# Two-block transformer on one core: block 1's mixer with its attention heads between the slabs of w_in, its rotation on VectorE, and three weight units prepared ahead of each expert

## The chip, the core and the metric

The kernel runs on one core of one Trainium2 chip. The metric is the time of one execution in microseconds (us) on the device. TensorE multiplies, VectorE and ScalarE work elementwise, GpSimd is a fourth engine, and SyncE issues most DMA transfers. In the profile they are PE (its weight loads PEld), DVE, ACT, POOL and SP.

## What is computed

The input x has 256 rows of 1024. Block 1 has two layers, each a mixer and a feed-forward part; block 2 has two layers with another mixer, the first with a dense and the second with an eight-expert feed-forward part. All weights are float32. The part that the change rebuilds is the mixer of block 1:

```python
proj = rms_norm(x, norm1_g) @ w_in          # 1024 x 3600
mq, mk, mv, mo, mi, mf, aq, ak, av = jnp.split(proj, ...)
qk = silu(centred_depthwise_conv(concat([mq, mk]), conv_w))       # 5 taps
h  = mlstm(q, k, v, gates) + flip(mlstm(flipped))                 # 4 heads of 128, both directions
hm = h * rsqrt(mean(h * h) + eps)                                 # by head
y_m = hm * head_norm_g * sigmoid(mo)
o_a = dilated_attention(rope(aq), rope(ak), av)                   # 8 heads of 64
x = x + concat([y_m, o_a]) @ w_out
```

The attention joins three dilated windows: a key is counted once for each window in which a query sees it, so a score's exponential is weighted by a count of 0 to 3. Every large product is made of three passes in a faster float32 format (float32r in the program): each operand is split into a high part and the rest, and high x high, rest x high and high x rest are added.

## The kernel before

**Weights.** All weights come as a stream of 499 units of 1 MB (128x2048), in the order in which they are used. SyncE loads a unit into a `raw` buffer when PE has used the unit that held it (`w_used`); ScalarE rounds it into `w_hi` (`high`, L636), VectorE subtracts to make `w_lo` (`low`, L919), and PE multiplies. A unit has 4 slabs of 128 rows by 512 columns. A slab is 6 matmuls in block 1 (3 passes for each of 2 groups of 128 tokens) and 3 in an expert. A column chunk of w_in is 8 slabs, two units, into a pair of PSUM banks; there are 7 chunks. Block 1 has 5 `raw` buffers and 4 `w_hi`, the experts 7 and 6.

**Order.** Every engine runs its own list of instructions, written by hand in the order of the source; what it needs of others it waits for by semaphores, and nothing behind a waiting instruction starts. `low(n)` and `high(n)` in these lists mean: make units up to the n-th of the layer now. So the place of `low`, of an eviction and of a head's steps in VectorE's list is the schedule.

**Mixer of block 1.** The chunks come in the order mq, mk, mv, aq, ak, av, mo (the loop over `c`, L1286 and following for VectorE, L728 and following for ScalarE, `product` and `after_w_in` for PE). An eviction of a chunk takes one token group on ScalarE and the other on VectorE. While the chunks run, VectorE makes the gates (`mlstm_gates`), the five taps (L1343, L1345), and after chunks 3 to 6 PE makes the decay matrices (`weights`, L1806 to L1811: a selector and a mask product twice each, both in plain float32), which ScalarE turns into exponentials. GpSimd rotates queries and keys (`rotary`, L548 to L553) once aq and ak are evicted. Before slab 4 of the last chunk PE turns the rotated rows (`turn_heads`), and VectorE copies them out into `aq_t` and `kz`. After the last chunk the heads follow without a weight product between them: `scores` and `mix` for the four mLSTM heads, then for each attention head `logits` (with the logarithm of the count as a mask, L1910), VectorE's maximum, ScalarE's exponential (L765), `turn_p` (L1924), VectorE's copy `turned` (L1430), and `attend` (L1932). Last come the normalised rows `y`, turned in two halves (L1700), the two column chunks of w_out (8 slabs each), the sum into x (L1051), and the feed-forward part.

**Experts.** The last expert units of a step are the 14 of the down projection; at the end of an expert PE gathers the rows of the next one (`gather`, L1723) and scatters the result (`scatter`, L2119). Two units of the next expert are made ahead (`LEAD = 2`). The end of an expert on VectorE reads:

```python
low(28 + 14)
low_four(xe_hi[:, 0, :], xe_lo[:, 0, :])
low(EXPERT_UNITS + 1)
low_y(1)
low_four(xe_hi[:, 1, :], xe_lo[:, 1, :])
low(EXPERT_UNITS + 2)
add(1)
```

`low_y(1)` makes the low part of the second half of the expert's result; PE's `scatter(1)` waits for it.

Of the kernel before, what the change touches and what calls it, by code (L numbers as in the profile page):

```python
# [18 lines left out]
F32 = mybir.dt.float32  # L19
# [7 lines left out]
P = 128  # L27
S = 256
# [18 lines left out]
BIG = 1e30  # L47

# [12 lines left out]
LEAD = 2  # L61
# [114 lines left out]
for _n, _w in (("ident", P), ("lnc", TT * S), ("dmask", 2 * P), ("cos", TT * 32), ("sin", TT * 32),  # L176
               ("sel", MH * P), ("causal", P), ("reset", 2 * S), ("iota", NE)):
    CONST[_n] = (_at, _w)
    _at += _w
# [12 lines left out]
def constants():  # L192
# [14 lines left out]

    put("lnc", np.where(count > 0, np.log(np.maximum(count, 1)) * AD ** 0.5, -BIG))
    after = i[:, None] > i[None, :]
    put("dmask", np.stack([np.where(after, BIG, 0), np.where(after.T, BIG, 0)], 1))  # L210
# [9 lines left out]
    return c  # L220


# [4 lines left out]
    "pool_step": (3, 0, 0, 0, 0),  # L227
# [5 lines left out]
    "hi_made": (50, 63, 42, 42, 0),  # L233
    "t_hi": (28, 37, 9, 9, 0),
    "gw_high": (1, 2, 0, 0, 0),
    "act_step": (4, 10, 0, 0, 1),
# [11 lines left out]
    "dve_step": (47, 84, 0, 0, 8),  # L248
# [9 lines left out]
    "num_read": (1, 0, 0, 0, 0),  # L258
    "amax_made": (8, 0, 0, 0, 0),
    "pts_made": (8, 0, 0, 0, 0),  # L260
    "rows_ready": (2, 12, 0, 0, 0),
# [36 lines left out]
def program(nc, t, debug=()):  # L298

    with ExitStack() as ctx:  # L300
# [26 lines left out]
        for i in range(LO_SLOTS[0]):  # L327
# [9 lines left out]
        const = take("const", [P, N_CONST])  # L337
        pc1 = take("pc1", [P, N_PC1])
# [32 lines left out]
                    ("pt", [P, 2, 384]))  # L371
        wexp_at = o
        o += 2 * 384
        assert o <= rows, (o, rows)
        qk, v, mo, g16, aqk, art, av = *a.values(), *b1.values()
        ct, aq_t, kz, pt = b2.values()
# [51 lines left out]
        def mixed(d, tt, h):  # L428

            if h < 3:  # L430
                return bank[2 * d + tt][:, h * (MD + 1):(h + 1) * (MD + 1)]
            i = 2 * d + tt
            return bank[7][:, i * (MD + 1):(i + 1) * (MD + 1)] if i < 3 else bank[5][:, 0:MD + 1]
# [5 lines left out]
        ident = cst("ident")  # L439

# [36 lines left out]
        def _(sp):  # L477
            me = Place(raised)

            def load(first, step, k):  # L480
                unit = step * UNITS[me.body] + (first + k)
# [26 lines left out]

            for k in range(LEAD):
                load(first + UNITS[1], NE, k)  # L510
            sp.wait_ge(s.busiest_known.sem, 1)
            with sp.If(sp.value_load(busiest[0:1, 0:1], min_val=0, max_val=S) > P):
                with sp.Fori(0, NE) as expert:
                    me.enter(3, expert)
                    for k in range(LEAD, UNITS[3] + LEAD):
                        load(first + UNITS[1], expert, k)
# [7 lines left out]
        def _(pool):  # L524
# [14 lines left out]
            def rotary():  # L539

                for tt in range(TT):
                    src = aqk[:, tt, :].rearrange("p (h two c) -> p h two c", two=2, c=32)
                    dst = art[:, tt, :].rearrange("p (h two c) -> p h two c", two=2, c=32)
                    cos = cst("cos")[:, tt * 32:tt * 32 + 32].unsqueeze(1).to_broadcast([P, 16, 32])
                    sin = cst("sin")[:, tt * 32:tt * 32 + 32].unsqueeze(1).to_broadcast([P, 16, 32])

                    tmp = rot_tmp
                    pool.tensor_tensor(dst[:, :, 0], src[:, :, 0], cos, ALU.mult)  # L548
                    pool.tensor_tensor(dst[:, :, 1], src[:, :, 0], sin, ALU.mult)
                    pool.tensor_tensor(tmp[:, 0], src[:, :, 1], sin, ALU.mult)  # L550
                    link(pool.tensor_tensor(tmp[:, 1], src[:, :, 1], cos, ALU.mult))
                    pool.tensor_tensor(dst[:, :, 0], dst[:, :, 0], tmp[:, 0], ALU.subtract)
                    last = pool.tensor_tensor(dst[:, :, 1], dst[:, :, 1], tmp[:, 1], ALU.add)  # L553
                    if tt < TT - 1:
                        link(last)
                    else:
                        last.then_inc(*me.up(s.rotated))

# [1685 lines left out]
```

## Time and profile before

| | us |
|---|---|
| median of 3 runs (2250.3 to 2252.67) | 2252.2 |
| the profiled execution, its own time | 2253.08 |
| its span, first to last instruction | 2251.4 |
| PE busy in the span | 2121.0 (94%) |
| VectorE busy | 1625.2 (72%) |
| ScalarE busy | 1188.0 (53%) |
| GpSimd busy | 75.3 (3%) |
| share of the chain that ended last: PE, VectorE, ScalarE | 84%, 12%, 2% |

The profile is of one execution; a time of the trace is counted from the span's start. A busy PE is not PE at its full clock: the granted clock has two levels, 2.4 GHz (1.00) and 1.2 GHz (0.50), and a stretch between them is a mean. Durations of matmuls overlap, so the cost of one in a row of equals is the distance of two starts.

### The profile page before, as it was taken

The page shows a single profiled execution, that of the slowest core. Times are in us where ns is not written, and L with a number is a line of the kernel's source. Part 1 is how long each engine was busy: PE and PEld are TensorE (multiplying, and loading weights), DVE is VectorE, ACT ScalarE, POOL GpSimd, SP SyncE. Part 2 cuts the span into 40 slices and gives each one's busy share as a digit, 9 for nine tenths or more (in the row PEclk, how much of TensorE's full clock was granted, in tenths as well). Part 3 has the DMA queues.
Part 4 walks back from the last instruction along what each step waited for, and adds up shares of the span by engine and source line. Part 5 has one row for each costly group of instructions (what it writes and reads, how often), then busy time and mean ns, then how long its engine had stood idle before and what let it go on. Part 6 is the DMA issues. An engine that isn't in the chain of part 4 may idle for free.

```text
span 2251.4 us, 24364 instructions
## 1 busy us (share of the span) xinstructions
PE 2121.0 (94%) x9880; PEld 1750.8 (78%) x9880; DVE 1625.2 (72%) x1554; ACT 1188.0 (53%) x1002; POOL 75.3 (3%) x78
## 2 busy tenths in 40 slices
PE   7988999998999897999887999999999999999996
PEld 6777888767788676888676888888888888888885
DVE  5775554676655476555475898889888888988897
ACT  4434543433543253443342776767676767767674
POOL 0300000030100101000100000000000000000000
PEclk9989999999999998999997999999999999999998
DMA  6313555430555343555334989989898989999894
GB/s 228 131 38 122 180 187 187 150 107 25 194 187 187 131 168 128 187 187 187 131 112 150 360 331 374 371 321 372 336 371 340 363 332 375 337 368 371 336 368 176
DMA packets 75077, 534.81 MB, mean 238 GB/s; under 512 B 8512, under 2 KB 8672, under 8 KB 10832
## 3 DMA queue, kind: packets, MB, share of 16 engines
q1 hardware_dynamic: 72688, 525.43, 62.7%
q0 software_dynamic: 2272, 7.76, 1.0%
q8 instruction: 81, 1.33, 0.2%
q14 instruction: 36, 0.29, 0.0%
HBM read 532.11 MB, written 1.05 MB: 237 GB/s over the span
## 4 chain that ended last, share of the span: by engine, by line
PE 84%; DVE 12%; ACT 2%; issue 1%; DMA 0%; DVEq 0%; SPq 0%; ACTq 0%
PE bank L2086 13%; PE bank L2088 13%; PE bank L2087 13%; PE bank L1681 12%; PE bank L1682 12%; PE bank L1683 12%; DVE w_lo L919 4%; PE bank L1700 2%; PE bank L1723 2%; PE bank L1709 1%; ACT w_hi L636 1%; DVE conv L1345 1%; PE bank L1932 1%; PE bank L1908 1%; PE bank L1910 1%
## 5 line engine op out<-in xcount | busy, mean ns | idle before, releaser
L919 DVE TENSOR_TENSOR w_lo<-raw,w_hi 128x2048 fp32r<-128x2048 f32 x499 | 1124.7, 2296 | 220.2 <-ACT w_hi L636 220.1
L636 ACT ACTIVATE w_hi<-raw 128x2048 fp32r<-128x2048 f32 x499 | 925.6, 1910 | 107.0 <-PE bank L1683 95.5
L1681 PE MATMUL bank<-w_hi,x_hi 128*128 128x512 f32 x944 | 381.6, 404 | 29.0 <-DVE x_lo L957 15.4
L1682 PE MATMUL bank<-w_hi,x_lo 128*128 128x512 f32 x944 | 375.0, 397 | 0.0
L1683 PE MATMUL bank<-w_lo,x_hi 128*128 128x512 f32 x944 | 375.0, 397 | 0.0
L2086 PE MATMUL bank<-w_hi,xe_hi 128*128 128x512 f32 x896 | 354.6, 396 | 6.9 <-DVE w_lo L919 6.9
L2088 PE MATMUL bank<-w_lo,xe_hi 128*128 128x512 f32 x896 | 349.6, 390 | 0.0
L2087 PE MATMUL bank<-w_hi,xe_lo 128*128 128x512 f32 x896 | 348.9, 389 | 0.0
L1681 PEld LDWEIGHTS bank<-w_hi,x_hi 128*128 128x128 f32 x944 | 182.5, 193 | 70.4 <-issue 33.0
L1683 PEld LDWEIGHTS bank<-w_lo,x_hi 128*128 128x128 f32 x944 | 181.6, 192 | 39.5
L1682 PEld LDWEIGHTS bank<-w_hi,x_lo 128*128 128x128 f32 x944 | 182.2, 193 | 36.2
L2086 PEld LDWEIGHTS bank<-w_hi,xe_hi 128*128 128x128 f32 x896 | 168.3, 188 | 44.5 <-issue 11.5
L2088 PEld LDWEIGHTS bank<-w_lo,xe_hi 128*128 128x128 f32 x896 | 168.2, 188 | 35.9
L2087 PEld LDWEIGHTS bank<-w_hi,xe_lo 128*128 128x128 f32 x896 | 168.4, 188 | 33.4
L2086 PE MATMUL bank<-w_hi,he_hi 128*128 128x512 f32 x448 | 176.6, 394 | 0.0
L2088 PE MATMUL bank<-w_lo,he_hi 128*128 128x512 f32 x448 | 174.6, 390 | 0.0
L2087 PE MATMUL bank<-w_hi,he_lo 128*128 128x512 f32 x448 | 174.4, 389 | 0.0
L1681 PE MATMUL bank<-w_hi,h_hi 128*128 128x512 f32 x344 | 134.5, 391 | 0.0
L1683 PE MATMUL bank<-w_lo,h_hi 128*128 128x512 f32 x344 | 133.9, 389 | 0.0
L1682 PE MATMUL bank<-w_hi,h_lo 128*128 128x512 f32 x344 | 133.8, 389 | 0.0
L2088 PEld LDWEIGHTS bank<-w_lo,he_hi 128*128 128x128 f32 x448 | 84.1, 188 | 17.8
L2087 PEld LDWEIGHTS bank<-w_hi,he_lo 128*128 128x128 f32 x448 | 84.2, 188 | 16.8
(305 smaller groups left out, 1832.8 us busy)
## 6 DMA issues: line engine op xcount, KB each, us to landing
raw<-in_weights SPq DMA_DIRECT2D x499, 1024.0 KB, 6.2
const<-in_const POOLq DMA_DIRECT2D x1, 1028.0 KB, 6.0
x<-in_x SPq DMA_DIRECT2D x2, 512.0 KB, 5.6
gb<-in_ln_mix_g POOLq DMA_DIRECT2D x2, 512.0 KB, 3.8
gb<-in_ln_mix_b POOLq DMA_DIRECT2D x2, 512.0 KB, 5.2
gb<-in_ln_ffn_g POOLq DMA_DIRECT2D x2, 512.0 KB, 3.7
gb<-in_ln_ffn_b POOLq DMA_DIRECT2D x2, 512.0 KB, 4.8
out_x<-x SPq DMA_DIRECT2D x1, 1024.0 KB, 3.9
```

Of the source, the lines that this page charges most:

```text
L636: act.activation(w_hi[splits.slot(body, step, k)][:, :], raw[slot][:, :], ACT.Copy).then_inc(*me.up(s.hi_made))
L919: dve.tensor_tensor(w_lo[slot][:, :], raw[slot][:, :], w_hi[high][:, :].bitcast(F32), ALU.subtract)\
L1345: op = dve.scalar_tensor_tensor(out=conv[:, blk, :], in0=ct[:, blk, j:j + S], scalar=w, in1=conv[:, blk, :], op0=ALU.mult, op1=ALU.add)
L1681: pe.matmul(out, hi[:, kt, rows], w_hi[high][:, cols], start=kt == 0, stop=False)
L1682: pe.matmul(out, lo[:, kt, rows], w_hi[high][:, cols], start=False, stop=False)
L1683: mm = pe.matmul(out, hi[:, kt, rows], w_lo[low][:, cols], start=False, stop=kt == kts - 1)
L1700: op = pe.transpose(bank[4 + slot][:, o:o + P], src(2 * i + j, tt), ident)
L1709: op = pe.transpose(b[:, j * P:(j + 1) * P], src(j), ident)
L1723: op = pe.matmul(b[:, j * P:(j + 1) * P], x[:, tt, cols], sel[:, tt, :], start=tt == 0, stop=tt == TT - 1)
L2086: pe.matmul(out, hi[:, kt // 4, rows], w_hi[high][:, cols], start=kt == 0, stop=False)
L2087: pe.matmul(out, lo[:, kt // 4, rows], w_hi[high][:, cols], start=False, stop=False)
L2088: mm = pe.matmul(out, hi[:, kt // 4, rows], w_lo[low][:, cols], start=False, stop=kt == kts - 1)
```

## The change

The chunks of w_in come in the order aq, ak, mq, mk, av, mv, mo (`W_IN`; SyncE loads the same units in that order). VectorE rotates queries and keys itself, in two halves between other work. PE makes all eight decay matrices between the slabs of chunk 5 (av), and the eight attention heads between the slabs of chunks 6 and 7; VectorE's taps, maxima and copies are dealt out among them. The masks of logits and decays are products in float32r with a large finite number (`FAR`) instead of plain float32, and the count is multiplied into the exponential when VectorE copies it (`turned`). w_out begins with the attention half of its rows while the mLSTM half is being normalised. Around the experts `LEAD` is 3, so three units are made ahead of every expert but the last pass.

```diff
+LEAD, LAST_LEAD = 3, 2
+W_IN = (3, 4, 0, 1, 5, 2, 6)
+LAYER1_ORDER = [2 * c + i for c in W_IN for i in range(2)] + [15, 17, 14, 16] + list(range(18, UNITS[0]))
...
@@ gpsimd
+                    pool.dma_start(masks_in[:, :], t["const"][:, N_CONST:]).then_inc(s.masks_landed.sem, 16)
...
-                pool.wait_ge(const_landed, 32)
-                rotary()
@@ scalar
+                high(7)
+                softplus(gabs[:, :, :])
+                high(8)
+                if layer == 0:
+                    act.wait_ge(s.masks_landed.sem, 16)
+                    act.activation(masks_r[:, :], masks_in[:, :], ACT.Copy).then_inc(s.masks_made.sem, 1)
+                evict(qk[:, 0, 0:512])
...
@@ scalar, an expert
-                high(28 + 14)
+                high(EXPERT_UNITS + 2)
 
                 high_four(xe_hi[:, 0, :])
                 high(EXPERT_UNITS + LEAD)
@@ vector
+                low(7)
+                mlstm_gates_in()
+                dve.wait_ge(const_landed, 32)
+                for r in out_read:
+                    dve.wait_ge(r, pairs.done(0, layer, 1))
+                rotary(0)
+                low(8)
+                rotary(1)
+                evict(qk[:, 1, 0:512])
+
+                mlstm_gates()
...
+                turned(0)
+                peak(1)
+                low(13)
+                taps(0, 3)
+                turned(1)
+                peak(2)
+                taps(0, 4)
+                taps(1, 0)
+                turned(2)
+                peak(3)
+                low(14)
...
+                low(18)
+                low_t(x_hi, x_lo, 4, 2, PC1["gout"])
...
@@ vector, an expert
-                low(28 + 14)
+                low(EXPERT_UNITS + 2)
                 low_four(xe_hi[:, 0, :], xe_lo[:, 0, :])
-                low(EXPERT_UNITS + 1)
+                low(EXPERT_UNITS + LEAD)
                 low_y(1)
                 low_four(xe_hi[:, 1, :], xe_lo[:, 1, :])
-                low(EXPERT_UNITS + 2)
                 add(1)
@@ tensor
-                pe.matmul(b[:, o:o + P], ident, mask, start=False, stop=True)
+                pe.matmul(b[:, o:o + P], ident_r, mask, start=False, stop=True)
...
+            def inside_w_in(c, kt):
...
+                if (c, kt) == (3, 2):
+                    chunk_read(2)
+                    turn(rows_of(qk), 2)
...
+                if c == 4:
+                    weights(kt)
+                if c >= 5:
+                    h = (c - 5) * 4 + kt // 2
+                    if kt % 2 == 0:
+                        turn_p(h)
+                        if h + 1 < AH:
+                            logits(h + 1)
+                    else:
+                        attend(h)
...
+                for c in range(2):
+                    out_rows(c, True, 12)
+                pe.wait_ge(*me.at(s.rows_ready, 2))
+                turn(rows_of(y), 2)
+                out_rows(0, False, 14)
+                out_rows(1, False, 14, lambda: turn_added(0))
```

**VectorE, third chunk.** Before, between the eviction of the second chunk and that of the third, VectorE has the gates and two units (L919 is a unit, L1321 an eviction; the names are the tiles written and read):

```order
L1321 TENSOR_SCALAR qk<-bank,small 128x512
L1069 TENSOR_SCALAR gi<-bank,pc_63 4x256
...
L1072 SCALAR_TENSOR_TENSOR gabs<-gz 4x512
L1076 SCALAR_TENSOR_TENSOR gz<-gz,gabs 4x512
...
L1088 TENSOR_TENSOR gm<-gcum,gmax 4x512
L919 TENSOR_TENSOR w_lo_171<-raw_164,w_hi_56 128x2048
L919 TENSOR_TENSOR w_lo_172<-raw_165,w_hi_57 128x2048
L1321 TENSOR_SCALAR v<-bank,small 128x4x128
```

And in the change (L962 is a unit, L1340 an eviction, L1351 to L1356 the rotation):

```order
L1115 SCALAR_TENSOR_TENSOR gabs<-gz 4x512
L1351 TENSOR_TENSOR art<-aqk,const 128x16x32
L1352 TENSOR_TENSOR art<-aqk,const 128x16x32
...
L1356 TENSOR_TENSOR art<-art,kz 128x16x32
L962 TENSOR_TENSOR w_lo_174<-raw_167,w_hi_57 128x2048
L1351 TENSOR_TENSOR art<-aqk,const 128x16x32
...
L1356 TENSOR_TENSOR art<-art,kz 128x16x32
L1340 TENSOR_SCALAR qk<-bank,small 128x512
L1122 SCALAR_TENSOR_TENSOR gz<-gz,gabs 4x512
```

The rotation, twelve instructions with a unit in the middle, now stands ahead of the third eviction, and the second part of the gates has moved behind it.

**VectorE, the end of an expert.** Before (L1629 is `low_y`, L1198 `low_four`, L1622 `add`):

```order
L919 TENSOR_TENSOR w_lo_170<-raw_163,w_hi_54 128x2048
L1198 TENSOR_TENSOR xe_lo<-bank,xe_hi 128x512
L919 TENSOR_TENSOR w_lo_171<-raw_164,w_hi_55 128x2048
L1629 TENSOR_TENSOR y_lo_154<-bank,y_hi 128x512
L1198 TENSOR_TENSOR xe_lo<-bank,xe_hi 128x512
L919 TENSOR_TENSOR w_lo_172<-raw_165,w_hi_56 128x2048
L1622 SCALAR_TENSOR_TENSOR acc<-bank,gates,acc 128x512 x2
```

And in the change (L1752 `low_y`, L1244 `low_four`, L1745 `add`):

```order
L962 TENSOR_TENSOR w_lo_172<-raw_165,w_hi_54 128x2048
L962 TENSOR_TENSOR w_lo_173<-raw_166,w_hi_55 128x2048
L962 TENSOR_TENSOR w_lo_174<-raw_167,w_hi_56 128x2048
L1244 TENSOR_TENSOR xe_lo<-bank,xe_hi 128x512
L962 TENSOR_TENSOR w_lo_175<-raw_168,w_hi_57 128x2048
L1752 TENSOR_TENSOR y_lo_156<-bank,y_hi 128x512
L1244 TENSOR_TENSOR xe_lo<-bank,xe_hi 128x512
L1745 SCALAR_TENSOR_TENSOR acc<-bank,gates,acc 128x512 x2
```

In both the first row is the expert's own last unit. Before, one unit of the next expert stood ahead of `low_y`; now all three do. ScalarE's list is changed alike: the third unit's `w_hi` stands ahead of the high part of the same result.

**PE, a head among the slabs.** In the change, chunk 6 reads like this from the fourth head on (L1790 to L1792 are a slab's passes, 6 rows to a slab, L1992 `turn_p`, L1976 and L1978 `logits`, L2004 `attend`):

```order
L1992 MATMUL bank<-const,pa 128x128 x4
L1976 MATMUL bank<-kz,aq_t 128x256
L1978 MATMUL bank<-masks_r 128x256
L1976 MATMUL bank<-kz,aq_t 128x256
L1978 MATMUL bank<-masks_r 128x256
L1790 MATMUL bank<-w_hi_57,x_hi 128x512
...
L1792 MATMUL bank<-w_lo_173,x_hi 128x512
L2004 MATMUL bank<-av,pts 128x65 x4
L1790 MATMUL bank<-w_hi_57,x_hi 128x512
```

Before, `turn_p`, `logits` and `attend` of consecutive heads followed each other with no slab between them.

## Rows read from the trace of the kernel before

**Rows 1.** Busy time of each mixer of block 1, up to w_up's second chunk
```profile
core 0: us, PE busy (x) PEld busy (x) DVE busy (x) ACT busy (x) POOL busy (x), PEclk, DMA share, GB/s
15.35:216.68 201.33, 185.17 (x885) 150.29 (x885) 137.45 (x221) 79.09 (x100) 24.16 (x21) 0.94 0.31 113
388.20:588.82 200.62, 183.63 (x893) 148.76 (x892) 136.75 (x222) 78.47 (x102) 25.70 (x24) 0.95 0.31 107
```

**Rows 2.** PE's longest wait in the first mixer: total us, times, longest
```profile
PE bank L1700 <- DVE aq_t L1308: 6.9, 1, 6.9
```

**Rows 3.** Timeline of PE: start, us, operation, tiles, shape, count, idle before
```profile
25.69 0.39 PE L1683 MATMUL bank<-w_lo,x_hi 128*128 128x512 f32 x1
25.92 0.28 PE L1738 MATMUL bank<-x_hi,gw_hi 128*16 128x256 f32 x1
26.04 0.28 PE L1739 MATMUL bank<-x_lo,gw_hi 128*16 128x256 f32 x1
...
90.71 0.49 PE L1808 MATMUL bank<-const 128*128 128x128 f32 x2
91.13 0.48 PE L1810 MATMUL bank<-gmax,const 4*128 4x128 f32 x2
...
167.97 0.61 PE L1924 MATMUL bank<-const,pa 128*128 128x128 f32 x4
168.42 0.60 PE L1908 MATMUL bank<-kz,aq_t 128*128 128x256 f32 x2
168.85 0.59 PE L1910 MATMUL bank<-const 128*128 128x256 f32 x2
169.28 0.59 PE L1908 MATMUL bank<-kz,aq_t 128*128 128x256 f32 x2
```

**Rows 4.** Busy time in stretches of the first mixer; the clock is PEclk
```profile
69.03:90.08 21.05, 21.05 (x81) 16.15 (x80) 13.18 (x24) 7.14 (x9) 0.00 (x0) 0.76 0.28 100
...
118.00:134.00 16.00, 12.11 (x46) 9.34 (x46) 8.20 (x13) 4.94 (x6) 0.00 (x0) 0.75 0.19 58
144.00:178.00 34.00, 28.27 (x188) 25.21 (x187) 26.99 (x71) 11.27 (x24) 0.00 (x0) 1.00 0.01 1
```

**Rows 5.** Timeline of VectorE, ScalarE and PE around the third chunk
```profile
45.92 0.68 DVE L1072 SCALAR_TENSOR_TENSOR gabs<-gz 4x512 f32<-4x512 f32 x1
...
48.57 0.63 ACT L680 ACTIVATE gabs<-gabs 4x512 f32<-4x512 f32 x1
...
54.96 1.03 PE L1700 MATMUL bank<-const,qk 128*128 128x128 f32 x8
```

**Rows 6.** VectorE by line (mean ns), and its taps without and with GpSimd's rotation
```profile
L1398 DVE TENSOR_TENSOR hm<-hm,sq 128x512 f32<-128x512 f32 x4 | 2.6, 682 | 0.0
...
78.87 6.80 DVE L1345 SCALAR_TENSOR_TENSOR conv<-ct,pc,conv 128x256 f32<-128x256 f32 x16
...
104.49 11.69 DVE L1345 SCALAR_TENSOR_TENSOR conv<-ct,pc,conv 128x256 f32<-128x256 f32 x16
```

**Rows 7.** Timeline of the end of expert 1, and PE's waits for units over the experts
```profile
1346.70 0.33 SPq L486 DMA_DIRECT2D raw<-in_weights  x1
...
1351.22 0.33 SPq L486 DMA_DIRECT2D raw<-in_weights  x1
...
1351.54 1.92 ACT L636 ACTIVATE w_hi<-raw 128x2048 fp32r<-128x2048 f32 x1 [0.64 <-DMA raw<-in_weights]
1356.67 0.60 ACT L894 ACTIVATE y_hi<-bank 128x512 fp32r<-128x512 f32 x1 [3.21 <-PE bank L2088]
...
1357.30 0.69 DVE L1629 TENSOR_TENSOR y_lo<-bank,y_hi 128x512 fp32r<-128x512 f32 x1 [4.07 <-ACT y_hi L894]
...
1358.17 0.48 PE L2119 MATMUL bank<-y_hi,sel_t 128*128 128x512 f32 x1
...
PE bank L2086 <- DVE w_lo L919: 6.9, 7, 1.0
...
2232.60 2.28 DVE L919 TENSOR_TENSOR w_lo<-raw,w_hi 128x2048 fp32r<-128x2048 f32 x1
```

More of the change, by code:

```diff
@@ L47 @@
 BIG = 1e30
+FAR = 2.0 ** 100
 LO_SLOTS = (5, 5, 7, 7, 7)
@@ L537, in _ @@
             pool.memset(ones[:, :], 1.0).then_inc(s.ones_set.sem, 1)
[L539 to L557, printed above, removed]
-            rot_tmp = kz[:, 0:4, :].rearrange("p a (b c) -> p (a b) c", c=32).rearrange(
-                "p (two h) c -> p two h c", two=2)
             for layer in range(DEPTH):
@@ new lines, in _ @@
+                low(10)
+                evict(qk[:, 1, 512:1024])
+                low(11)
+                dve.wait_ge(*me.next(s.am_full))
+                dve.tensor_copy(small[:, 64:96], bank[7][:, 0:32]).then_inc(*me.up(s.am_made))
+                channels(1)
+                dve.wait_ge(t_read, tbanks.done(0, layer, 7))
+                for i in range(2):
+                    b = tbank()
+                    dve.tensor_copy(aq_t[:, 2 * i:2 * i + 2, :].rearrange("p a b -> p (a b)"), b[:, :]).then_inc(t_read, 1)
@@ new lines, in _ @@
+                dve.wait_ge(*me.at(s.hm_made, 1))
+                for r in out_read:
+                    dve.wait_ge(r, pairs.done(0, layer, 6))
+                for tt in range(TT):
+                    dve.tensor_tensor(y[:, tt, 0:512], hm[:, tt, :], mo[:, tt, :], ALU.mult)
+                low(17)
+                dve.wait_ge(*me.next(s.hm_squared))
+                dve.tensor_scalar(small[:, 0:TT * MH], small[:, 32:32 + TT * MH], 1.0 / P, EPS, ALU.mult, ALU.add)\
+                    .then_inc(*me.up(s.rs_in))
@@ L1655, in _, with slab_rows, product @@
             me = Place(raised)
-            def product(hi, lo, kts, chunks, group=None, per_chunk=None, before={}):
+            def slab_rows(hi, lo, place, pair, first, last):
+                k, j = divmod(me.slab, SLABS)
+                high, low = splits.slot(me.body, me.step, k), units.slot(me.body, me.step, k)
+                if j == 0:
+                    pe.wait_ge(lo_made, units.done(me.body, me.step, k))
+                for tt in range(TT):
+                    out = bank[2 * pair + tt][:, :]
+                    rows = slice(tt * P, (tt + 1) * P)
+                    cols = slice(j * NW, (j + 1) * NW)
+                    pe.matmul(out, hi[:, place, rows], w_hi[high][:, cols], start=first, stop=False)
+                    pe.matmul(out, lo[:, place, rows], w_hi[high][:, cols], start=False, stop=False)
+                    mm = pe.matmul(out, hi[:, place, rows], w_lo[low][:, cols], start=False, stop=last)
+                if j == SLABS - 1:
+                    mm.then_inc(w_used, 1)
+                me.slab += 1
+            def product(hi, lo, kts, chunks, group=None, per_chunk=None, before={}, between=None):
                 for c in range(chunks):
@@ L1936, in _ @@
-                logits(0)
-                logits(1)
-                for h in range(AH):
-                    turn_p(h)
-                    if h + 2 < AH:
-                        logits(h + 2)
-                    attend(h)
-                product(x_hi, x_lo, KT, 2, 12, before=turn_rows(y, normalised))
-                before = turn_rows(x, added(7))
+                product(x_hi, x_lo, KT, 7, 0, before={} if layer == 0 else {(0, 2): lambda: turn_x(1)}, between=inside_w_in)
+                scores(3)
@@ new lines, in turn_added @@
+                def turn_added(half):
+                    for r in out_read:
+                        pe.wait_ge(r, pairs.done(0, layer, 7 + half))
+                    turn(rows_of(x, half * 512), 2)
+                for c in range(2):
[4 more added lines that the diff above has]
+                out_rows(1, False, 14, lambda: turn_added(0))
+                me.chunk += 2
```

766 lines of the change are left out of this document (421 added, 345 removed).

## The prediction

> **What bounds the kernel now.** I read the page first: PE is busy for 94% of the span and makes 84% of the chain that ended last, so a change counts by what it does to PE: its work, its waits and its clock. Then the busy time of the stretch that the change rebuilds. From the first slab of w_in to w_up's second chunk, the first layer takes 201.3 us, the second 200.6; PE idles 16.1 and 17.0 of them, and the granted clock is 0.94 and 0.95 [rows 1]. The clock has two levels, so 0.94 means that 12% of the stretch, 24 us, ran at 1.2 GHz and cost some 12 us; in the second layer 10. Third, the waits: the longest is PE's for the copies of the turned rows, 6.9 us, once [rows 2]. VectorE is busy for 137 us of 201: beside PE, but not far below it. Last the timeline of PE for the price of each kind of product [rows 3], and the end of an expert [rows 7].
>
> **Work that PE loses.** A float32 mask of 256 columns takes 0.43 us from start to start (168.85 to 169.28), a float32r product of 256 columns 0.12 (25.92 to 26.04) [rows 3]. The logits have two such masks a head, 16 a layer: 16 x 0.31 = 5.0 us. A float32 mask of 128 columns in the decay matrices takes 0.42 (90.71 to 91.13), as much as one of 256. What 128 columns cost in float32r no row shows. The four transposes of 128 columns, from 167.97 to 168.42, take 0.11 each; above, nothing may be won, as 128 and 256 cost alike there; below, half of the 0.12. I take 0.11, the row of the same shape: 16 x 0.31 = 5.0. Together 10 us a layer, 5 to 11.
> The Trainium skill (TensorE: Matmul & The Clock Gate, Part 1) says that back-to-back matmuls start N / 2.4 GHz plus about 2.5 ns apart, 56 ns at 128 columns; with it the masks would give 0.9 us a layer more, or 1.7 in all. The row's 0.42 for 128 columns, as much as for 256, shows that the columns alone don't set the price in this mix, so I stay with the rows.
>
> **Waits and clock that go.** All 16.1 and 17.0 us of idle lie in steps that the change rebuilds: the wait for the copies, the numerators ahead of the first heads, the last heads, the low parts of turned rows. I remove them and put the new ones below in their place. The clock: of the 12 us lost, about 2 are the kernel's first matmuls and stay; the gate products and masks from 69 to 90 ran at 0.76, the stretch around the longest wait, 118 to 134, at 0.75 [rows 4], 8 us at 1.2 GHz, of which half fell into the wait itself: a new wait of that kind costs about 2. I leave 5 lost in the first layer and 4 in the second: 7 and 6 won.
>
> **What VectorE takes on.** A 128x512 operation between two SBUF tiles takes 0.68 us alone, 0.62 in a row [rows 6]; twelve a layer are 7.5 us. GpSimd's rotation goes, and with it what it did to VectorE: sixteen taps took 6.8 us without it and 11.7 beside it [rows 6]. So VectorE gains about as much as it pays, and its total is no reason against the change; the place of the rotation is. Follow the third chunk of the first layer. Today the gates' absolute values are made at 46.6 (45.92 + 0.68) [rows 5]. In the change one more unit stands ahead of them, 1.9 us on ScalarE and, after it, 2.2 on VectorE [rows 7], and some handing over: 51.0. Then the first half of the rotation, 3.8: to 54.9. The next unit waits for ScalarE, which has its softplus first: 2.6 us (46.6 to 49.2, by the end of the last row of it [rows 5]) from 51.0, then 1.9 for the unit: 55.6; VectorE's part 57.8; second half of the rotation 61.6; only then VectorE's half of the third chunk's eviction, 62.4. PE ends that chunk at 55.0 [rows 5], does two slabs of the fourth (12 matmuls of 0.23 [rows 3], 2.7) and then waits at the turn of these rows from 57.7 to 62.4: **4.7 us a layer**, new.
> In chunks 6 and 7 a head costs PE 0.45 (turn) + 1.1 (logits, two float32 products of 0.43 and two of 0.12) + 0.9 (attend, eight small matmuls at the 0.11 of the transposes) + 2 x 1.37 (slabs) = 5.2 us. VectorE has 1.6 for the head itself and, dealt out, four units (9), seven groups of four taps (1.7 each by the 6.8 for sixteen, 11 with a cheaper first), two evictions, the normalising and part of the mLSTM products (10): 30 over eight heads, so 5.4 a head against 5.2, and some more where `scores` come in between. PE will wait in places: about 1 us at the fifth and sixth head and 1 for handing over. At w_out's second half one unit (2.2) stands ahead of the low part of the turned rows: 2.1. The turn of x's second half needs the last sum, behind another unit of which part is hidden: 1.3. w_up's second chunk needs a unit that ScalarE starts only after the scale r, and r comes some 7 us after that sum while the first chunk has 8 to 9 us left, too few for r and a unit of 1.9 + 2.2: 1.5 to be safe. Sum of new waits: 4.7 + 2 + 2.1 + 1.3 + 1.5 = 11.6, between 8 (no lag at the heads) and 25 (a microsecond and a half at each head).
> A layer: 10 + 16.1 + 7 - 11.6 = 21.5, and 10 + 17.0 + 6 - 11.6 = 21.4 in the second: **43 us less**.
>
> **Costed at nothing.** The masks' transfer of 0.4 MB rides on GpSimd's queue, whose packets take 1.0% of the page's span; the copy on ScalarE (below 1 us) falls into PE's wait for VectorE, else it would cost itself. The units keep size and number, in another order. The squares move to ScalarE, 3 us beside 11 us of w_out; without that cover 3 a layer.
>
> **The experts.** PE waits 1.0 us for the third unit at each of seven transitions, 6.9 in all [rows 7]; three units ahead take that away. But what stands ahead of `low_y` now? The third unit is issued at 1351.22; the second, issued at 1346.70, kept ScalarE waiting until 1351.54, 4.8 later [rows 7]: so the third lands at about 1356.0, 0.7 before the result is there (1356.67). ScalarE takes it first, to 1357.9; VectorE's part lasts 2.2, to 1360.1; then `low_y`, 0.7: 1360.8 instead of 1358.0. PE's scatter starts at 1358.17 today and would wait until then: 2.7. A transition is 2.7 - 1.0 = 1.7 longer, and some of these idle stretches will leave the clock at 1.2 GHz for a while: I add 0.5. Seven times 2.2 is 15. After the last expert only two units are ahead and none stands between `low_four` and `add`: 2.2 less (the unit at 2232.60 [rows 7]). **13 us more**; bounds: 9 less (all of 6.9 and 2.2 won) and 24 more (a transfer that lands 2 us late each time).
>
> **Sum.** The profiled execution took 2253.1 us: - 43 + 13 gives 2223; the median of the runs is 0.9 below it: **2222 us**.
>
> **The rivals.**
> The lead pays: third units land early enough that nothing waits for them, the experts get 9 faster instead of 13 slower, 2222 - 22 = 2200. For it: the wait of 6.9 is real. Against: the unit can't be issued before PE has used an earlier one of the down projection, and the issue at 1351.22 is that. Chance 0.15.
> VectorE falls behind at the heads: it is at 5.4 us a head with no slack, and `turned` stands behind a unit and taps, up to 3.9 us. Each head then costs PE 1 to 2 us more; 16 heads, 16 to 32: about 2243. Against: 137 busy us before held 11 of contention that goes. Chance 0.13.
> The clock turns it round: small float32 products and waits between slabs keep PE at 1.2 GHz in chunks 5 to 7. These hold about 69 us of PE work a layer; each 10% of it at the lower level costs 7 us, so from 22% on the change is slower; with all of chunk 5 so, 2 x 26, it is 2274. For it: 69 to 90, gate products and masks, ran at 0.76 [rows 4]. Against: 144 to 178, nothing but small products, at 1.00 [rows 4]. Chance 0.04.
> The Trainium skill (TensorE: Matmul & The Clock Gate, Part 1, "A second HAM failure mode") tells of a kernel whose small idle gaps between groups of matmuls made the clock go up and down; that is this rival, and the clock of 1.00 from 144 to 178 speaks against it.
>
> **How the numbers follow.** My case has 0.68. Its own bounds, 5 on the masks, 8 to 25 on the new waits and 24 on the experts, give 2210 to 2240; the range reaches to the first rival below and the second above: 2198 to 2244. A measurement of this kernel can tell about 0.2% from no change, 4.5 us. Within that lies only the worse part of the second rival, 0.04; slower is the third and its neighbourhood, 0.05; faster 0.91.
>
> **What would show it.** On PE, a wait of about 4.7 for VectorE's `qk` inside the fourth chunk, in each layer; waits for `pts` of below 1 us; float32r masks of 128 columns at 0.11 from start to start; w_up's second chunk some 22 us earlier in each layer; at seven transitions a wait of `scatter` for `y_lo` of about 2.7 in place of the 1.0 for a unit. It is wrong if the wait in the fourth chunk is under 2 us, if heads wait over 1 us each, if the clock in chunks 5 to 7 is below 0.9, or if the scatter does not wait.

## The result and the profile after

The change takes **2235.6 us** in the median of 7 runs (2229.4 to 2243.1), the kernel before 2252.2 (2247.9 to 2253.3): a ratio of 0.9937, with a 95% interval of 0.9917 to 0.9957. That is 16.6 us less by the medians and 14 by the ratio, where 30 were forecast. The profiled execution took 2239.86, with a span of 2237.8. Its runs lie 14 us apart, those of before 5.

Where the time went shows at once in the two mixers, from the first slab of w_in to w_up's second chunk (the windows of the change, columns as in [rows 1]):

```profile
core 0: us, PE busy (x) PEld busy (x) DVE busy (x) ACT busy (x) POOL busy (x), PEclk, DMA share, GB/s
15.36:198.12 182.76, 172.82 (x852) 140.38 (x853) 131.12 (x237) 80.06 (x116) 4.71 (x10) 0.96 0.36 128
...
369.62:559.90 190.28, 180.31 (x862) 145.37 (x861) 130.59 (x238) 78.86 (x117) 5.75 (x12) 0.92 0.32 114
```

The first layer is 18.6 us shorter than in [rows 1], the second only 10.3, and the same work runs at 0.96 in one and at 0.92 in the other. The next windows cut each layer into the fourth chunk, the fifth, and the sixth and seventh together:

```profile
54.44:76.85 22.41, 17.57 (x80) 14.17 (x78) 18.25 (x22) 8.85 (x8) 1.80 (x1) 0.85 0.35 123
76.85:106.09 29.24, 29.24 (x132) 21.22 (x133) 16.44 (x31) 10.41 (x23) 0.00 (x0) 0.94 0.16 54
106.09:155.29 49.20, 49.18 (x299) 42.88 (x297) 40.74 (x97) 25.34 (x32) 0.00 (x0) 1.00 0.29 106
...
407.71:429.78 22.07, 17.23 (x79) 13.91 (x78) 18.66 (x22) 8.53 (x7) 1.80 (x1) 0.90 0.39 134
429.78:467.75 37.97, 37.97 (x131) 26.92 (x132) 16.13 (x31) 9.99 (x23) 0.00 (x0) 0.70 0.10 35
467.75:516.94 49.19, 49.16 (x299) 42.88 (x297) 40.73 (x97) 25.34 (x32) 0.00 (x0) 1.00 0.28 106
```

Read the fifth chunk, the one with the decay matrices: 29.24 us in the first layer, 37.97 in the second, in both without any idle time of PE, at 0.94 and 0.70. At 0.70, 60% of it, 23 us, ran at 1.2 GHz; 20 of them in one piece, from 431.25 to 451.25, where the granted clock reads 0.50. The sixth and seventh chunk, with the heads, agree to 0.01 us and ran at 1.00, with 0.03 us of waits.

The waits of PE, answering to [rows 2] and [rows 7] (total us, times, longest):

```profile
PE bank L2294 <- DVE y_lo L1752: 18.8, 7, 3.3
...
PE bank L1828 <- issue: 9.7, 2, 4.8
...
PE bank L1828 <- DVE x L1578: 2.3, 2, 1.1
```

The first is the scatter's wait for the low part of an expert's result, seven times 2.5 to 3.3; the second the turn in the fourth chunk, 4.84 in each layer. For it the profile names no releaser ("issue"), but VectorE's eviction into `qk`, which stands behind the rotation, ends just ahead of it, at 62.06 (61.32 + 0.74):

```profile
61.32 0.74 DVE L1340 TENSOR_SCALAR qk<-bank,small 128x512 f32<-128x512 f32 x1
...
62.16 1.09 PE L1828 MATMUL bank<-const,qk 128*128 128x128 f32 x4 [4.84 <-issue]
```

The end of an expert in the change:

```profile
1455.61 1.91 ACT L641 ACTIVATE w_hi<-raw 128x2048 fp32r<-128x2048 f32 x1 [2.15 <-DMA raw<-in_weights]
...
1457.43 0.58 ACT L937 ACTIVATE y_hi<-bank 128x512 fp32r<-128x512 f32 x1
1457.56 2.29 DVE L962 TENSOR_TENSOR w_lo<-raw,w_hi 128x2048 fp32r<-128x2048 f32 x1 [1.65 <-ACT w_hi L641]
...
1459.77 0.68 DVE L1752 TENSOR_TENSOR y_lo<-bank,y_hi 128x512 fp32r<-128x512 f32 x1
...
1460.51 0.50 PE L2294 MATMUL bank<-y_hi,sel_t 128*128 128x512 f32 x1 [2.66 <-DVE y_lo L1752]
```

ScalarE waits for the third unit's transfer, makes its high part, and only then the high part of the result; VectorE the same; PE's scatter comes last. From the first scatter, 28.3 us earlier than before, to the end, 13.6 earlier, the experts cost 14.7 (925.9 us, before 911.2).

So the waits came as forecast, the experts too, and the clock did not. Two theories went into the first runs: the missing time is the clock in the fifth chunk; or it is the experts, whose third unit may land late in some runs.

### The profile page after: what moved, and what is told of

Read it like the earlier page. It is cut to its first block, busy times and chain, and to the rows that moved or that the text cites. A ratio compares the mean times of both kernels' runs of the same rounds, so it can differ in the third digit from the quotient of the medians.

```text
span 2237.8 us, 24286 instructions
## 1 busy us (share of the span) xinstructions
PE 2110.9 (94%) x9816; PEld 1744.1 (78%) x9816; DVE 1614.0 (72%) x1586; ACT 1188.3 (53%) x1033; POOL 34.3 (2%) x55
## 4 chain that ended last, share of the span: by engine, by line
PE 86%; DVE 7%; ACT 3%; DMA 2%; issue 2%; DVEq 0%; SPq 0%; ACTq 0%
PE bank L2261 13%; PE bank L2263 13%; PE bank L2262 13%; PE bank L1790 12%; PE bank L1792 12%; PE bank L1791 12%; PE bank L1828 2%; DMA raw<-in_weights 2%; DVE w_lo L962 2%; ACT w_hi L641 2%; PE bank L1837 1%; PE bank L1851 1%; PE bank L2004 1%; PE bank L1976 1%; PE bank L2198 1%
## 5 line engine op out<-in xcount | busy, mean ns | idle before, releaser
L962 DVE TENSOR_TENSOR w_lo<-raw,w_hi 128x2048 fp32r<-128x2048 f32 x499 | 1123.4, 2289 | 257.9 <-ACT w_hi L641 257.6
L1790 PE MATMUL bank<-w_hi,x_hi 128*128 128x512 f32 x944 | 384.8, 408 | 28.1 <-DVE x_lo L1000 12.3
L1792 PE MATMUL bank<-w_lo,x_hi 128*128 128x512 f32 x944 | 376.3, 399 | 0.0
L1790 PEld LDWEIGHTS bank<-w_hi,x_hi 128*128 128x128 f32 x944 | 182.7, 194 | 67.9 <-issue 28.1
L1792 PEld LDWEIGHTS bank<-w_lo,x_hi 128*128 128x128 f32 x944 | 182.2, 193 | 40.0
L1790 PE MATMUL bank<-w_hi,h_hi 128*128 128x512 f32 x344 | 134.5, 391 | 0.0
L1792 PE MATMUL bank<-w_lo,h_hi 128*128 128x512 f32 x344 | 133.9, 389 | 0.0
L921 ACT ACTIVATE sg_e<-bank 128x512 f32<-128x512 f32 x56 | 33.6, 599 | 132.1 <-PE bank L2263 132.1
```

The costliest lines, as they stand in the source:

```text
L921: act.activation(sg_e[:, :], b[:, :], ACT.Silu).then_inc(out_read[0], 1)
L962: dve.tensor_tensor(w_lo[slot][:, :], raw[slot][:, :], w_hi[high][:, :].bitcast(F32), ALU.subtract)\
L1790: pe.matmul(out, hi[:, place, rows], w_hi[high][:, cols], start=first, stop=False)
L1792: mm = pe.matmul(out, hi[:, place, rows], w_lo[low][:, cols], start=False, stop=last)
```

## The experiments

**The mixer alone.** Two units ahead of an expert, and its end as in the kernel before:

```diff
-LEAD, LAST_LEAD = 3, 2
+LEAD, LAST_LEAD = 2, 2
...
-                low(EXPERT_UNITS + 2)
+                low(28 + 14)
                 low_four(xe_hi[:, 0, :], xe_lo[:, 0, :])
-                low(EXPERT_UNITS + LEAD)
+                low(EXPERT_UNITS + 1)
                 low_y(1)
                 low_four(xe_hi[:, 1, :], xe_lo[:, 1, :])
+                low(EXPERT_UNITS + 2)
                 add(1)
```

> The change with two units ahead of an expert, as before it; the mixer stays. Clock theory (the missing 13 us are TensorE's clock in the fifth chunk of w_in, and the experts cost what the sum gave them, 14.7 us from the first scatter to the end in the profiled run): scatters wait for nothing, seven experts take 124.7 us each, and the time is 14 to 15 below the change, near 2221, with runs still some 10 us apart, since the clock falls or stays in the fifth chunk as before. Rival, the experts (the third unit lands late, in some runs by much, and that is the miss): the time falls by 20 or more, to 2213 or below, and the runs lie within 5 us of each other as they did before the change.

Measured: 2221.1 us, 0.9871 (0.9850 to 0.9892). The six runs make two groups, 2213 to 2217 with a mean clock of 0.973 and 0.974, and 2225 to 2226 with 0.969, some 10 us apart; the two fifth chunks above differ by 8.7. In its profile both fifth chunks were of the short kind:

```profile
78.35:107.63 29.28, 29.28 (x132) 21.12 (x133) 16.45 (x31) 10.42 (x23) 0.00 (x0) 0.94 0.16 53
431.03:460.21 29.18, 29.18 (x132) 21.10 (x133) 16.29 (x31) 10.35 (x23) 0.00 (x0) 0.94 0.16 52
```

The experts give back their 14.5 us (from the first scatter to the end it is 911.2 again, as before the change), and the spread stays: it belongs to the mixer. The rival fell.

**The result ahead of the third unit.** Three units ahead, but in another order on VectorE and, alike, on ScalarE:

```diff
                 low_four(xe_hi[:, 0, :], xe_lo[:, 0, :])
-                low(EXPERT_UNITS + LEAD)
                 low_y(1)
                 low_four(xe_hi[:, 1, :], xe_lo[:, 1, :])
+                low(EXPERT_UNITS + LEAD)
                 add(1)
```

> The change with the high and low part of an expert's result ahead of the third unit's, three units ahead as in the change. Clock theory: the scatter's waits of 2.5 to 3.3 us go, and with them the low clock behind them; experts take 123.7 us, the mixer is untouched: 2213 to 2216, 20 to 22 less. Rival, the experts: the third unit, now last, comes too late for the next expert and PE waits for it as it waited for a unit before, 1 us or more at each of seven transitions; 2220 or above.

Measured: 2212.8 us, 0.9816 (0.9797 to 0.9835); again two groups, 2204 to 2205 and 2213. The wait for `y_lo` is gone and no wait for a unit took its place. The median is 8.3 below the mixer alone, but it falls into the upper group here and between the groups there; group by group the distance is 11 to 12. From the first scatter to the end the profiled execution takes 899.7 us, 11.5 less than the mixer alone and 26.2 less than the change, where 20 to 22 were expected. So the lead is worth more than the 9 us of the first rival, once the result does not stand behind it.

**The third eviction ahead of the second half of the rotation.**

```diff
                 rotary(0)
+                evict(qk[:, 1, 0:512])
                 low(8)
                 rotary(1)
-                evict(qk[:, 1, 0:512])
```

> The change with VectorE's third eviction moved ahead of the second half of the rotation. Both theories: the wait of 4.84 us at the turn in the fourth chunk goes in both layers, 9.7 us, and the clock that was low right after it (62 to 66.5 us of the first layer) gives back 2 a layer: 13 to 14 less, 2222. Clock theory in its first form (the wait is what lets the clock fall again in the fifth chunk): the fifth chunk then runs at 1.00 in both layers, another 1.7 and 11.4 less in a run like the profiled one. Clock theory in its second form (the small products of the fifth chunk themselves let it fall): the fifth chunk still shows stretches at 0.5 in at least one layer, 0.70 to 0.95 on the mean.

Measured: 2226.0 us, 0.9898 (0.9881 to 0.9914), 9.6 less than the change. The fourth chunk has no wait and runs at 1.00, but the fifth, reached earlier, has new ones (PE's timeline, first layer):

```profile
72.90 1.06 PE L1828 MATMUL bank<-const,qk 128*128 128x128 f32 x8 [1.19 <-issue]
75.15 0.48 PE L1961 MATMUL bank<-gmax,const 4*128 4x256 f32 x1 [1.19 <-DVE small L1487]
```

The fourth eviction stands behind the tenth unit, and the copy of the decays' sums behind the eleventh. The fifth chunks ran at 0.90 and 0.89: taking the wait away did not keep the clock up. With new waits inside these chunks (2.4 us, 0.9 in the second layer) this run alone does not part waits from products. The padded selectors below do: there the wait of 4.84 us stays in each layer, and the fifth chunks run at 1.00 and 0.93. With that the first form of the clock theory fell.

**No selectors.** Each decay matrix leaves out the running maxima:

```diff
-                pe.matmul(b[:, 0:S], sel, gmax[:, d, :], start=True, stop=False)
...
-                pe.matmul(b[:, S:S + P], sel, gmax[:, d, q0:q0 + P], start=True, stop=False)
-                pe.matmul(b[:, S:S + P], ident_r, mask, start=False, stop=True).then_inc(*me.up(s.w_full))
+                pe.matmul(b[:, 0:S], ident_r, late, start=True, stop=True)
+                pe.matmul(b[:, S:S + P], ident_r, mask, start=True, stop=True).then_inc(*me.up(s.w_full))
```

> The change with the two selector products of each decay matrix left out, so the running maxima are missing in the decays (16 products a layer, plain float32 with 4 rows); a float32r mask of 256 columns stands in the place of the first pair. The work left out is about 1.0 us a matrix, 16 us for both layers. Clock theory, second form: with these products gone the fifth chunk runs at 1.00 in both layers, 13 us more in a run like the profiled one, so 27 to 30 less, and the runs lie close together. If something else lowers the clock there (the wait in the fourth chunk, the turned rows, the tiny products of the gates), the fifth chunk still has stretches at 0.5 and the time falls by some 16.

Measured: 2205.5 us (2204.1 to 2206.8), 30 less than the change, and for the first time all runs within 3 us. The fifth chunks took 19.0 and 19.9 us, at 1.00 and 0.91. The selector products are what lets the clock fall for long; the 0.91 of the second layer is a short fall that stays without them. They differ from the slabs and masks around them in two things: plain float32, and 4 rows. (Sixteen tiny products of the gates a layer, 4 by 4, have 4 rows too; they stand at the end of the fourth chunk and are kept.) Two runs part the two things.

**Selectors in float32r, still 4 rows.**

```diff
-                pe.matmul(b[:, 0:S], sel, gmax[:, d, :], start=True, stop=False)
+                pe.matmul(b[:, 0:S], sel, gmx_hi[:, d, :], start=True, stop=False)
+                pe.matmul(b[:, 0:S], sel, gmx_lo[:, d, :], start=False, stop=False)
...
```

> The change with each plain float32 selector product replaced by two float32r ones, of the high part of the running maxima and of the rest (the selector is 0 and 1, so nothing is lost); ScalarE makes the high part, VectorE the rest, 0.7 us each, while PE has slabs. A matrix costs about 0.7 us less: 11 us for both layers. Theory (the plain float32 selector products let the clock fall): the fifth chunk runs near 1.00 in both layers, 2 more in a run where the clock falls briefly and 13 in one where it falls for long; 2208 to 2216, and the runs lie within 4 us, as without the selectors. Rival (products with 4 rows let the clock fall in either format): the fifth chunk still has stretches at 0.5, the runs lie 8 us and more apart, 2220 to 2226 in the median.

Measured: 2222.9 us, 0.9873 (0.9859 to 0.9887), one of five runs at 2237.5, which is the profiled one:

```profile
77.78:109.73 31.95, 31.95 (x131) 24.31 (x132) 16.79 (x31) 10.66 (x23) 0.00 (x0) 0.79 0.16 53
431.39:461.58 30.19, 30.19 (x132) 23.11 (x132) 16.36 (x31) 10.32 (x23) 0.00 (x0) 0.84 0.17 52
```

In both layers the clock fell further than the 0.94 of the short kind, so the long fall does not need plain float32. The other four runs had a mean clock of 0.971 to 0.973: the long fall is not in every run, as it was not in every run of the change. Whether float32r makes it rarer, five runs do not tell.

**Products of 128 rows in the selectors' place.**

```diff
-                pe.matmul(b[:, 0:S], sel, gmax[:, d, :], start=True, stop=False)
+                pe.matmul(b[:, 0:S], ident, x[:, 0, 0:S], start=True, stop=False)
...
```

> The change with the selector products replaced by plain float32 products of the same columns with 128 rows (the identity by rows of x in place of the selector by the running maxima, which are missing in the decays); as many, and as long at the same clock. Theory 'format' (plain float32 products among slabs let the clock fall): nothing changes, 2230 to 2243 with the fifth chunk at 0.70 to 0.95. Rival 'four rows' (it is these products' 4 rows): the fifth chunk runs at 1.00 in both layers, 2225 to 2229, and the runs lie within 4 us.

Measured: 2216.5 us (2212.4 to 2218.8), 0.9839 (0.9826 to 0.9851). The fifth chunks took 22.6 and 24.2 us at 1.00 and 0.93; 'four rows' had said 1.00 in both, and runs within 4 us, which lie 6.4 apart. The time fell by more than either theory said, since such a product is not as long as one of 4 rows but shorter.

**The selectors padded to 128 rows** with zeros, which leaves the result as it is:

```diff
+        gmax_rows = at("gmax_rows", y_at, [P, 2, S])
+        gmax = gmax_rows[0:4, :, :]
...
+                pool.memset(gmax_rows[:, :, :], 0.0)
...
-                sel = cst("sel", 4)[:, h * P:(h + 1) * P]
+                sel = cst("sel")[:, h * P:(h + 1) * P]
...
-                pe.matmul(b[:, 0:S], sel, gmax[:, d, :], start=True, stop=False)
+                pe.matmul(b[:, 0:S], sel, gmax_rows[:, d, :], start=True, stop=False)
...
```

> The change with the running maxima in a tile of 128 rows (rows 4 to 127 zero, set by GpSimd) and the selector's 128 rows, so that the selector products have 128 rows and give what they gave with 4. Theory 'four rows' (products with 4 rows take longer and let the clock fall for long; in either format): as with the rows of x in their place, a matrix takes 0.8 us in place of 1.46, 11 us for both layers, and the fifth chunk stays at 0.93 or above in both layers: 2213 to 2219, runs within 7 us. Rival (something in the rows of x kept the clock up): 2224 to 2230, with a run in which the fifth chunk falls below 0.85.

Measured: 2219.3 us (2214.5 to 2220.3), 0.9855 (0.9838 to 0.9873), 16 less than the change. First the fifth chunks, then one decay matrix, of this kernel:

```profile
77.24:99.87 22.63, 22.63 (x133) 19.76 (x133) 16.55 (x31) 10.88 (x23) 0.00 (x0) 1.00 0.22 76
422.78:446.95 24.17, 24.17 (x132) 21.01 (x132) 16.70 (x31) 10.86 (x23) 0.00 (x0) 0.93 0.20 72
```

```profile
88.15 0.60 PE L1966 MATMUL bank<-gmax_rows,const 128*128 128x256 f32 x2
88.40 0.41 PE L1968 MATMUL bank<-masks_r 128*128 128x128 f32 x1
88.64 0.44 PE L1970 MATMUL bank<-gmax_rows,const 128*128 128x128 f32 x2
88.83 0.31 PE L1971 MATMUL bank<-masks_r 128*128 128x128 f32 x1
88.98 0.45 PE L1795 MATMUL bank<-w_hi,x_hi 128*128 128x512 f32 x1
```

And the same matrix in the change, also at 1.00:

```profile
91.58 0.69 PE L1961 MATMUL bank<-gmax,const 4*128 4x256 f32 x2
92.20 0.33 PE L1963 MATMUL bank<-masks_r 128*128 128x128 f32 x1
92.46 0.48 PE L1965 MATMUL bank<-gmax,const 4*128 4x128 f32 x2
92.87 0.33 PE L1966 MATMUL bank<-masks_r 128*128 128x128 f32 x1
93.04 0.44 PE L1790 MATMUL bank<-w_hi,x_hi 128*128 128x512 f32 x1
```

From the first selector to the slab it is 0.83 us here, 1.46 there; for sixteen matrices that makes 10 of the 16 us, which leaves some 6 to the clock. Whether it is the 4 rows themselves or the longer time that such a product takes that lets the clock fall, no run parts.

**The kernel before, padded in the same way** (the same edit, and nothing else):

> The kernel before with the same padding alone. Theory 'four rows': a matrix takes 0.6 to 0.7 us less, 10 us for both layers, and the stretch after the fourth chunk (69 to 90 us of the first layer, at 0.76) runs at 0.95 or above, 4 to 5 a layer in the runs that have this fall: 2237 to 2240. Rival (there the clock fell for the plain float32 masks or the gate products): the stretch stays at 0.76 to 0.85, 2242 or above.

Measured: 2249.3 us (2247.8 to 2250.4), 0.9996 (0.9987 to 1.0005). Neither theory said this, and the profile tells why. The fourth, fifth and sixth chunk, with the gate products and masks among them, are 9.0 us shorter, 43.08 in place of the 52.06 from 56.28 to 108.34 before, and at 1.00. But PE now arrives earlier at VectorE and GpSimd, which run the taps and the rotation side by side (windows, then timelines of PE, VectorE and GpSimd, first layer):

```profile
55.49:98.57 43.08, 42.71 (x216) 35.82 (x217) 36.03 (x40) 17.65 (x20) 12.61 (x7) 1.00 0.43 148
98.57:173.97 75.40, 56.16 (x315) 48.79 (x314) 54.93 (x114) 25.04 (x41) 9.31 (x7) 0.86 0.11 41
```

```profile
106.25 1.06 PE L1705 MATMUL bank<-const,art 128*128 128x128 f32 x8 [1.95 <-issue]
116.36 1.97 PE L1705 MATMUL bank<-const,art 128*128 128x128 f32 x8 [9.05 <-DVE aq_t L1313]
```

```profile
97.86 8.58 DVE L1350 SCALAR_TENSOR_TENSOR conv<-ct,pc,conv 128x256 f32<-128x256 f32 x6
...
106.36 4.29 DVE L1350 SCALAR_TENSOR_TENSOR conv<-ct,pc,conv 128x256 f32<-128x256 f32 x10
```

```profile
104.72 1.43 POOL L555 TENSOR_TENSOR art<-art,kz 128x512 f32<-128x512 f32 x1
```

PE waits 1.95 us for the end of the rotation (104.72 + 1.43) and 9.05, once 6.9 [rows 2], for the copies behind the taps, of which six took 8.6 us beside the rotation and ten 4.3 after it; the stretch from the seventh chunk to w_out grows from 70.0 to 75.4 us, and its clock falls from 0.90 to 0.86. In the second layer the three chunks are 9.0 us shorter too, and the stretch behind them grows from 67.2 to 76.0. So 14 of 18 us are given back in the two profiled executions: in the old order the end of w_in was set by VectorE and GpSimd. The clock speaks for 'four rows' all the same: the three chunks ran at 1.00 in both layers, where the kernel before had 0.90 in both and 0.76 in the stretch of [rows 4].

**The rotation back on GpSimd.** `rotary` moves into GpSimd's list behind the second eviction:

```diff
-                rotary(0)
                 low(8)
-                rotary(1)
                 evict(qk[:, 1, 0:512])
```

> The change with the rotation back on GpSimd, after the second eviction; VectorE's third eviction then follows the eighth unit. Prediction's view (it is the rotation's place that costs, and beside GpSimd VectorE's operations take 1.7 times as long): the wait of 4.84 in the fourth chunk goes, but VectorE's 14 us of work between 51 and 73 us of the layer become some 22, so a wait of 3 to 8 us comes in its place later in the fourth or fifth chunk: 2230 to 2240, no clear gain. Rival (VectorE has slack there): no new wait, 13 less as forecast for the eviction's move, 2222.

Measured: 2230.1 us (2226.2 to 2245.0), 0.9917 (0.9894 to 0.9940), with the median inside the spread of the change. The wait in the fourth chunk shrinks to 2.9 us in each layer; no second one appears. Ahead of this eviction VectorE now stands idle for 4.45 us (first layer) until ScalarE has made the high part of the eighth unit. The second fifth chunk fell to 0.70 again. So neither view holds: VectorE is slowed, but less of it lies on the path than the prediction's view had. On which engine the rotation runs decides little here; where the eviction stands, behind the eighth unit or ahead of it, decides more.

**Plain float32 masks again.**

```diff
-        masks_r = take("masks_r", [P, 6 * P], F32R)
+        masks_r = take("masks_r", [P, 6 * P])
```

> The change with the masks of logits and decays in plain float32 again, all else kept. The prediction's term was 10 us a layer; by the change's own rows a head's logits fell by 0.6 and a decay matrix by 0.4, 8.3 a layer. So 17 us more than the change, 2252, if the term is right and the clock is no worse; 20 by the prediction's rows. If the float32r masks pay by the clock as well: 2260 and above, with chunks 6 and 7 below 1.00.

Measured: 2241.3 us (2238.0 to 2246.9), 0.9952 (0.9939 to 0.9966): 5.7 more than the change, not 17. An estimate that tells work from clock is span times mean clock, the time that the same execution would take at 2.4 GHz throughout; it is good to some 2 us, the last digit of the clock. It is 2174 to 2178 us in the five runs, 2160 to 2165 in the seven of the change. The work is some 13 us longer, 6.3 a layer. The mean clock is 0.970 to 0.973, where the change had 0.966 to 0.972, and hides about half of that. The heads' chunks run at 1.00 as before, and take 52.9 us in place of 49.2.

**All repairs together**: the padding, the eviction and the order of an expert's end as above, and these moves on VectorE:

```diff
                 channels(0)
+                evict(qk[:, 1, 512:1024])
+
                 low(10)
-                evict(qk[:, 1, 512:1024])
-
-                low(11)
                 dve.wait_ge(*me.next(s.am_full))
                 dve.tensor_copy(small[:, 64:96], bank[7][:, 0:32]).then_inc(*me.up(s.am_made))
+                low(11)
...
-                low(18)
                 low_t(x_hi, x_lo, 4, 2, PC1["gout"])
...
+                add_out(1)
                 low(20)
-                add_out(1)
```

> The change with everything that the runs so far point to: padded selectors, the third eviction ahead of the second half of the rotation, an expert's result ahead of the third unit, and on VectorE the fourth eviction ahead of the tenth unit, the copy of the decays' sums ahead of the eleventh, the turned rows of w_out ahead of the eighteenth, the last sum into x ahead of the twentieth. Sum: 22 for the experts, 19 for the padding, 10 to 13 for the eviction, 4 to 8 for the order around w_out: 2236 - 58 = 2178, 2170 to 2186. If the waits only move (VectorE late at the heads, which PE now reaches 5 us earlier): 2186 to 2195.

Measured: **2175.3 us** (2173.9 to 2176.4), 0.9667 (0.9654 to 0.9680) of the kernel before, 60 below the change, with runs within 3 us. Its mixers:

```profile
15.28:182.81 167.53, 162.81 (x852) 136.58 (x853) 130.72 (x237) 80.08 (x116) 5.26 (x11) 1.00 0.39 139
354.30:520.08 165.78, 162.19 (x861) 136.63 (x860) 129.91 (x238) 78.75 (x117) 6.29 (x13) 0.99 0.37 131
```

## Why the prediction missed, step by step

**The step that failed** is the clock: "the gate products and masks from 69 to 90 ran at 0.76 ... I leave 5 lost in the first layer and 4 in the second: 7 and 6 won". The products that made that 0.76 did not go: eight selectors of 4 rows stand in that stretch (70.8 to 75.9), and the change moves all eight decay matrices of a layer into one chunk. By length times what is missing to 1.00 (an estimate from two digits, about 1 us each way), the two mixers lost 12.1 + 10.0 us to the clock before and 7.3 + 15.2 after: 13 were forecast as won, and 0.4 more were lost. Of the loss after, 1.8 and 11.4 stand in the fifth chunk, 3.4 and 2.2 in the fourth with its new wait, and 1.8 a layer in w_out's second half, which runs at 0.87 behind its wait. The prediction had named the sign: in chunks 5 to 7 the clock is 0.98 in the first layer, but 0.87, below its 0.9, in the second. One reading behind the term was wrong as well: the 2 us kept for the kernel's first matmuls are not among the 12 lost, as the row from 15.35 to 20.40 reads 1.00, although its products start 0.43 us apart.

The time lies inside 2198 to 2244, but with about half of the forecast gain. The mixers gave 29 us in the profiled execution where 43 were forecast, and the clock makes 13.4 of these 14. Two smaller misses, below, partly cancel, which is luck: the masks gave 6 less, the waits took 3 less; some 2 us stay without a place.

**Why the third rival was held too small.** Its argument was the stretch from 144 to 178, "nothing but small products, at 1.00" [rows 4]. Those have 128 rows; the selectors have 4, and nothing in that stretch does. It came partly true: not all of chunks 5 to 7, but the fifth, in one layer by 11 us. Without that clock term the sum, 43 - 13 less in the mixers and 13 - 3.5 more in the experts, is 20.5 less; span times mean clock fell from 2183.9 by 19 to 24 in the seven runs, helped by the two misses that partly cancel.

**The masks** were sized too large: 10 us a layer forecast, 6.3 by the estimate above. A head's part held as a sum (logits from 1.7 to 1.1, 5.0 a layer), though a mask of 256 columns took 0.30 to the next start (110.45 to 110.76, 111.00 to 111.30) and not 0.12: the plain products beside it lie closer to their next start than the 0.43 of before, at 0.25. In the decay matrices masks of 128 columns took 0.26 and 0.17 (92.20 and 92.87 above), not 0.11, and with plain masks a matrix takes 1.70 in place of 1.46 (100.71 to 102.41 in that run): 1.9 a layer where 5.0 were forecast. The 0.42 of a mask of 128 columns [rows 3] was put down to the mask, but in a padded matrix even a plain float32 mask of 128 columns takes 0.22 (83.75 to 83.97 in the padded kernel before): the rest belonged to the products of 4 rows beside it.

**The waits** came where they were worked out. In the fourth chunk 4.84 for 4.7; at w_out's second half 1.89 for 2.1; at the turn of x 1.1 for 1.3; at w_up's second chunk 2.1 for 1.5; at the heads none for 2, so "VectorE falls behind" fell. PE's idle time in both mixers is 19.9 us, 23.2 forecast.

**The experts** cost 14.7 for 13, by the mechanism given: scatters that wait 2.5 to 3.3 for 2.7. "The lead pays" failed, but not for the reason given against it, the late issue of the third unit: with nothing but the order of two lists changed, no unit is waited for, and the lead pays 11.5 us.

The Trainium skill (TensorE: Matmul & The Clock Gate, Part 1, "HAM oscillation — how this bites in real kernels") explains a falling clock by PE's idle gaps while it waits for data. In the fifth chunk the profile shows no idle time of PE, and 23 us of 38 ran at 1.2 GHz: here the clock fell without such a gap in the chunk. The gap of 4.84 us in the fourth chunk does not explain it either, as the padded kernel has it too. **What stays open** is why the clock falls for 2 to 4 us in one execution and for 23 in the next of the same kernel, and what in the products of 4 rows does it.

## What to carry to other kernels

Before a step is counted as gone, ask whether its instructions go or only move: here the low clock moved along with them. Price a small product with its neighbours in the row, and look at its rows, not only its columns. And where a unit is made ahead, put it behind what the engine that is waiting needs next; a lead that pays 11 us cost 15 by its place in two lists.

## What was not expected of the hardware

A plain float32 product of 4 rows and 256 columns took 0.62 us to the next start, one of 128 rows 0.25 ahead of a float32r mask (91.58 to 92.20, 88.15 to 88.40). Ahead of a plain mask it was 0.63 (90.08 to 90.71 in the kernel before) and 0.43 (83.32 to 83.75 in the padded kernel before), all at 1.00. As the neighbour counts, the whole matrix is the better price: 1.46 against 0.83. Zeros added to the operands made the changed kernel 16 us faster. The Trainium skill (TensorE: Matmul & The Clock Gate, "Why this matters for your kernels") says that a single product of 32 rows takes as long as one of 128; no run here has 32 rows, but with 4 it took 1.5 to 2.5 times as long as with 128. With 4 rows the fifth chunk ran at 0.70 to 0.95 in the profiles of the kernels with the new order, with 128 at 0.93 to 1.00. Beside GpSimd's rotation a tap of VectorE took 1.4 us in the padded kernel before, 0.4 after it; by [rows 6] it had been 0.7.
